# Query blocks moved within SBUF to their heads' places, and the samples' query-key product at the fourth pooling chunk

### What does this kernel compute?

```python
h = rmsnorm(x, g_mix_pre)
proj = jnp.einsum('ntd,de->nte', h, w_in)
u = proj[..., :POOL_WIDTH]                      # 1024
q, k, v = [proj[..., POOL_WIDTH + i*ATTN_WIDTH:POOL_WIDTH + (i+1)*ATTN_WIDTH].reshape(n, t, 8, 128)
           for i in range(3)]
q = rope(q, pos)                                # first 32 of 128 dimensions
k = rope(k, pos)
pool_out, pool_state = pool_mix(u, pool_prev, pos, w_pool, pool_scale)
if k_past is None:
    attn = dilated_attention_prompt(q, k, v)
else:
    attn = dilated_attention_sample(q, k, v, k_past, v_past)   # scores against the cache and the token's own key
mixed = jnp.concatenate([pool_out, attn.reshape(n, t, ATTN_WIDTH)], axis=-1)
x = x + rmsnorm(jnp.einsum('nte,ed->ntd', mixed, w_out), g_mix_post)
# then cross-attention into 256 memory tokens and a squared-ReLU MLP of 4 * 2048
```

### What was edited?

A query block goes from its staging buffer straight to its heads' partitions in `qT` by SBUF-to-SBUF transfers: 8 transfers of 16 partitions for each of the two rotary blocks, 2 transfers for each of the other six, 28 in all in place of 8 stores and 4 reads. The scratch, the reads and their flags are gone; whoever waited for them waits for all the moves. `prod` is computed ahead of the windows of chunk index 3 instead of index 1. VectorE waits for all moves at index 2, ahead of the first map's copies.

```diff
-        self.q_d = nc.dram_tensor("q_scr", [1024, NT], BF16).ap()
...
@@ pe_sample_scores
         if s == 0:
-            pe.wait_ge(*self.d_qa(2))
-            pe.wait_ge(*self.d_qb())
+            for i in range(8):
+                pe.wait_ge(*self.d_qm[i % 3](i, self.q_parts(i) - 1))
@@ act_queries
             if i >= 3:
-                act.wait_ge(*self.d_qo[i % 3](i - 3))
+                act.wait_ge(*self.d_qm[i % 3](i - 3, self.q_parts(i - 3) - 1))
@@ dve_pool
-            if k == 1:
+            if k == 3:
 
                 dve.wait_ge(*self.d_kt("m", 2))
-                dve.wait_ge(*self.d_qa(2))
-                dve.wait_ge(*self.d_qb())
                 dve.tensor_tensor(out=self.prod[:, :, :], in0=self.qT[:, :, 1024:1028], in1=self.kT[:, :, 2048:2052], op=ALU.mult).then_inc(self.sdv.up("prod"), 1)
             if k == 2:
                 for kk in range(46, 52):
                     dve.wait_ge(*self.d_ko[kk % 6](kk))
-                for i in range(5, 8):
-                    dve.wait_ge(*self.d_qo[i % 3](i))
+                for i in range(8):
+                    dve.wait_ge(*self.d_qm[i % 3](i, self.q_parts(i) - 1))
@@ the moves
+    def q_rows(self, i):
+        if i < 2:
+            return [(16 * h, 16 * h + 16, h, 16 * i) for h in range(8)]
+        out = []
+        a = 128 * (i - 2)
+        while a < 128 * (i - 1):
+            b = min(128 * (i - 1), (a // 96 + 1) * 96)
+            out.append((a - 128 * (i - 2), b - 128 * (i - 2), a // 96, 32 + a % 96))
+            a = b
+        return out
...
     def sp_q(self, i):
...
-        sp.dma_start(out=self.q_d[i * 128:(i + 1) * 128, :], in_=self.qst[i % 3][:, :]).then_inc(self.d_qo[i % 3].up(i), 16)
+        for k, (lo, hi, h, d) in enumerate(self.q_rows(i)):
+            sp.dma_start(out=self.qT[d:d + hi - lo, h, :], in_=self.qst[i % 3][lo:hi, :]).then_inc(self.d_qm[i % 3].up(i, k), 16)
@@ sp_queries
-        self.sp_q(0)
-        self.sp_q(1)
...
-        for i in range(2):
-            sp.wait_ge(*self.d_qo[i](i))
-            sp.dma_start(out=self.qT[16 * i:16 * i + 16, :, :], in_=self.q_d[128 * i:128 * (i + 1), :].rearrange("(h d) t -> d h t", d=16)).then_inc(self.d_qa.up(i), 16)
-        for i in range(2, 5):
+        for i in range(8):
             self.sp_q(i)
-        for i in range(2, 5):
-            sp.wait_ge(*self.d_qo[i % 3](i))
-        sp.dma_start(out=self.qT[32:128, 0:4, :], in_=self.q_d[256:640, :].rearrange("(h d) t -> d h t", d=96)).then_inc(self.d_qa.up(2), 16)
-        for i in range(5, 8):
-            self.sp_q(i)
-        for i in range(5, 8):
-            sp.wait_ge(*self.d_qo[i % 3](i))
-        sp.dma_start(out=self.qT[32:128, 4:8, :], in_=self.q_d[640:1024, :].rearrange("(h d) t -> d h t", d=96)).then_inc(self.d_qb.up(), 16)
         self.sp_keys()
```

More of the change, by code:

```diff
@@ L559, in flags @@
         self.d_wp = dma("w_pool"); self.d_sp = dma("pool_state_in")
-        self.d_kp = dma("k_in_earlier"); self.d_kt = dma("k_in"); self.d_qa = dma("q_in_first"); self.d_qb = dma("q_in_rest")
+        self.d_kp = dma("k_in_earlier"); self.d_kt = dma("k_in");
         self.d_v = [dma("v_in%d" % i) for i in range(4)]
@@ L573, in flags @@
         self.d_vo = [dma("v_out%d" % i) for i in range(3)]; self.d_vb = [dma("v_scratch%d" % i) for i in range(4)]
-        self.d_vs = dma("v_sample_out"); self.d_po = dma("pool_state_out"); self.d_qo = [dma("q_out%d" % i) for i in range(3)]
+        self.d_vs = dma("v_sample_out"); self.d_po = dma("pool_state_out"); self.d_qm = [dma("q_moved%d" % i) for i in range(3)]
         self.d_x1 = [dma("x1_out%d" % i) for i in range(4)]; self.d_x2 = [dma("x2_out%d" % i) for i in range(4)]
@@ L2066, in sp_pool, with q_parts @@
         sp.dma_start(out=self.o_pool, in_=self.upo[:, :, :].rearrange("p c k -> p (c k)")).then_inc(self.d_po.up(4), 16)
+    def q_rows(self, i):
[8 more added lines that the diff above has]
+        return out
+    def q_parts(self, i):
+        return len(self.q_rows(i))
     def sp_q(self, i):
```

### What does the profiler show before the change?

One profiled execution on the slowest core, in us unless ns is written; L12 is line 12 of the kernel. 1 busy time (PEld: TensorE's weight loads), 2 busy tenths in 40 slices (PEclk: granted clock), 3 DMA queues, 4 the chain that ended last, 5 costly groups with the idle time before them and its releaser, 6 DMA issues.

```text
span 1811.6 us, 32125 instructions; the slowest of 8 cores (1787.8 to 1811.6 us)
## 1 busy us (share of the span) xinstructions
PE 1628.2 (90%) x11936; PEld 1114.7 (62%) x11952; DVE 673.1 (37%) x1372; ACT 533.6 (29%) x1016; POOL 69.8 (4%) x138
## 2 busy tenths in 40 slices
PE   4599999985699998866779999999999999999994
PEld 1256565553488887754456666666666666666663
DVE  2212331115544154654410554334553335531157
ACT  2123321110166346546445111221112221123221
POOL 1000000101001000000000000000000000000000
PEclk9799999997899999988889999999999999999997
DMA  9934586996997553489554433424424334244345
GB/s 221 181 96 154 163 163 159 182 172 111 162 229 144 97 157 120 113 178 200 145 94 94 94 68 73 94 53 88 85 57 94 67 74 94 53 88 82 99 119 168
DMA packets 101671, 221.26 MB, mean 122 GB/s; under 512 B 10384, under 2 KB 72336, under 8 KB 96912
## 3 DMA queue, kind: packets, MB, share of 16 engines
q0 software_dynamic: 17488, 111.87, 35.1%
q1 hardware_dynamic: 84032, 107.33, 21.0%
HBM read 287.60 MB, written 43.44 MB: 183 GB/s over the span
## 4 chain that ended last, share of the span: by engine, by line
PE 79%; DMA 9%; DVE 6%; ACT 3%; issue 2%; SPq 0%; ACTq 0%; POOL 0%; DVEq 0%; POOLq 0%
PE bank L1027 24%; PE bank L1058 20%; PE bank L665 7%; PE bank L857 6%; PE bank L652 5%; PE bank L1072 4%; PE bank L742 3%; PE bank L812 2%; PE bank L637 2%; DMA wall<-w_in_l 2%; DMA vbufA<-v_scr 2%; DMA q_scr<-qst 2%; PE bank L827 2%; DMA xr<-xm_r 2%; PE bank L833 1%
## 5 line engine op out<-in xcount | busy, mean ns | idle before, releaser
L1027 PE MATMUL bank<-mixed,w 128*128 128x384 bf16 (+1 forms) x3072 | 454.6, 310 | 18.0 <-DVE mixed L1724 18.0
L1027 PEld LDWEIGHTS bank<-mixed,w 128*128 128x128 bf16 x3072 | 300.8, 98 | 167.1 <-issue 21.1
L1058 PE MATMUL bank<-hid,w 128*128 128x384 bf16 (+1 forms) x2496 | 364.7, 308 | 0.0
L1058 PEld LDWEIGHTS bank<-hid,w 128*128 128x128 bf16 x2496 | 243.3, 97 | 119.3
L1817 DVE TENSOR_TENSOR YA<-YA,bank 128x384 f32<-128x384 f32 (+1 forms) x288 | 138.7, 509 | 409.3 <-PE bank L1058 399.8
L1450 ACT ACTIVATE rl<-bank 128x384 f32<-128x384 f32 (+1 forms) x192 | 87.6, 456 | 585.5 <-PE bank L1027 585.4
L652 PE MATMUL bank<-hT,wall 128*128 128x384 bf16 (+2 forms) x832 | 133.0, 319 | 29.6 <-DVE hT L1513 16.0
L1817 DVE TENSOR_TENSOR YB<-YB,bank 128x384 f32<-128x384 f32 (+1 forms) x288 | 138.3, 509 | 28.5 <-PE bank L1058 19.5
L652 PEld LDWEIGHTS bank<-hT,wall 128*128 128x128 bf16 x832 | 82.4, 100 | 78.0 <-issue 44.9
L857 PE MATMUL bank<-mixed,wo 128*128 128x256 bf16 (+1 forms) x1024 | 119.3, 276 | 3.2 <-DVE mixed L1682 3.2
L665 PE MATMUL bank<-wall,hT 128*128 128x512 bf16 x544 | 120.4, 383 | 0.0
(11 more groups left out here) (153 smaller groups left out, 1237.0 us busy)
## 6 DMA issues: line engine op xcount, KB each, us to landing
w<-w_ff_l POOLq DMA_DIRECT2D x30, 2048.0 KB, 14.7
wall<-w_in_l POOLq DMA_DIRECT2D x32, 512.0 KB, 20.4
x_scr<-Y SPq DMA_DIRECT2D x24, 512.0 KB, 6.9
wo<-w_out_l POOLq DMA_DIRECT2D x16, 512.0 KB, 16.0
x<-xp SPq DMA_DIRECT2D x8, 768.0 KB, 11.1
x<-xm SPq DMA_DIRECT2D x8, 768.0 KB, 9.9
xr<-xm_r SPq DMA_DIRECT2D x12, 512.0 KB, 6.0
xr<-x_scr SPq DMA_DIRECT2D x12, 512.0 KB, 8.4
```

Of the source, the lines that this page charges most:

```text
L1027: m = pe.matmul(out=bk[:, 0:hi - lo], lhsT=w[:, ft, c, :], rhs=self.mixed[:, c, lo:hi], start=(c == 0), stop=(c == 15))
L1058: m = pe.matmul(out=bk[:, 0:hi - lo], lhsT=self.w2[k % 4][:, cc, dc * 128:(dc + 1) * 128], rhs=self.hid[j % 3][:, cc, lo:hi], start=(cc == ...
```

### How long did it take before?

| | kernel before |
|---|---|
| time, median of 3 runs | 1811.86 us (1809.95 to 1813.53) |
| profiled execution: time / span of its slowest core | 1812.66 us / 1811.6 us |
| spans of the 8 cores | 1787.8 to 1811.6 us |
| TensorE matmul busy | 1628.2 us (90%) |
| TensorE weight load busy | 1114.7 us (62%) |
| VectorE / ScalarE / GpSimd busy | 673.1 / 533.6 / 69.8 us |
| chain that ended last | TensorE 79%, DMA 9%, VectorE 6%, ScalarE 3% |
| of it, the store of `qst` to `q_scr` | 2% |
| granted TensorE clock, mean of the core | 0.960 |

### What was predicted before the run?

DMA was taken as the limit. About 24.7 us of TensorE idle removed, about 4 us of waiting added, net of a faster map about 23 us left: 1790 us, range 1783 to 1803.

### What happened to the run time?

The edit saved 1.0% of the run time.

The changed kernel takes 1791.1 us, the median of 4 runs (1789.62 to 1794.02), against 1810.9 us of the kernel before (1808.52 to 1813.53, 4 runs): the ratio is 0.9896 with a 95% interval of 0.9874 to 0.9917, so 15 to 23 us less. Some executions of any of these kernels fall into a slower state, in which one die's clock is lower; every time and ratio here is of the others. The profiled execution took 1791.95 us, and its slowest core, now core 6, spans 1790.9 us (granted clock 0.967, the median of each die). TensorE is busy for 1629.0 us, as before: what went is idle time.

A forecast was written before the change was run, and what follows sets the result against it.

The forecast's parts named there:

- a faster map after the shorter stall: TensorE's first pooling map and following matmuls ran slow after idling: 12 map matmuls took 3.58 us, 1.74 later; a little gained.
- The wait removed: TensorE's first pooling map, idle 25.5 us before its start at 426.88, can start near 402, about 24.7 us earlier.
- Removed: the read-back, and `prod` from the front of the second windows.: VectorE's second windows no longer follow `prod`, which waited 24.7 us for the last query read-back; their input was evicted by 394.7.
- The wait given back: `prod` now stands behind VectorE's third windows, some 5.8 us; TensorE waits about 4 us at the first sample scores.
- What limits this is DMA: its share is 1.0.: DMA share 1.0 until 401, 0.98 to 427; without scratch writes some 2.1 MB less, 12 us at 182 GB/s.
- Issued at 380.5, it should land between 392 and 408; up to 6 us may come back there.: The last move of the queries, which the map's copies now wait for; up to 6 us may be lost again.
- Everything behind the stall: The values load (29.81 us), then attention, follow TensorE's progress and so move with it.
- The strongest way to the other side: 28 smaller moves crawl behind GpSimd's loads, landing near 435; ScalarE waits for buffers, TensorE stands still longer: 1820 us.

### Why was the prediction right in its sum, and which steps of it missed?

The prediction was 1790 us, from about 24.7 us of stall removed and about 4 us given back at the samples' scores, with a faster map after the shorter stall: 23 us net, of which it kept 22. The kernel took 1791.1 us. The main cause of the outcome: the last transfer of the query blocks lands some 19 us sooner after its issue, because the bytes that used to stand ahead of it in SyncE's queue are gone, and no read-back follows it. It landed 10.6 us after its issue instead of 29.7 us, with 9.0 us more for the read-back before. That this backlog is the cause is shown by one edit: with as many bytes put back into SyncE's queue as copies that nobody waits for, the last transfer took 29.5 us again and the stretch from the first query matmul to the first prompt score went from 144.3 back to 154.6 us. TensorE's wait ahead of the first pooling map fell from 25.5 to 1.2 us, and that stretch from 163.5 to 144.3 us (medians of the cores).

The wait removed. The prediction said that the map would start as soon as VectorE can make the windows, with its 24.7 us wait gone. It did: 1.2 us of TensorE's wait are left. The stretch has lost 19.1 us net.

"Removed: the read-back, and `prod` from the front of the second windows." The prediction counted both as what frees VectorE. The second half of this step missed. With the moves kept and `prod` put back at the second windows, it waited for no move, TensorE had no wait for it, and the stretch was 137.7 us instead of 144.3; that kernel took 1787.5 to 1792.2 us in its three runs, beside 1796.5 to 1798.1 us in four runs of the changed kernel on the same chip, and its stretch is shorter on every core. With the scratch kept and `prod` alone moved, the kernel still gained 0.6% (ratio 0.9922 to 0.9966), but through turning one 25.5 us wait of TensorE into one of 11.6 us for the last store and one of 3.5 us for the read-back. So the new place of `prod` helped while the queries arrived late; beside the moves it is a loss of 6.6 us.

The wait given back. VectorE was to be late with `prod`, and TensorE to wait about 4 us for it at the samples' scores. That was right, 4.27 us on the trace. What it brings with it was left out: the clock was granted at 0.50 (1.2 GHz) behind it, and 16 matmuls took 5.12 us on the slowest core (3.99 to 5.12 us on the eight), where the kernel with the moves and `prod` at its old place needs 2.60. The prediction had seen this effect behind the long stall and counted it only as a gain. These 1.4 to 2.5 us are of the size of the difference between the forecast saving of some 22 us and the measured 19.8, which is itself within the interval of 15 to 23. That the sum came so near is in part luck: it held back about 1 us for a late last move, which cost nothing, and left out the half-clock matmuls, which cost more.

"What limits this is DMA: its share is 1.0." This step missed. The prediction expected the scratch writes that are gone, 2.1 MB, to take 12 us off the phase because the engines are full. With the bytes of the scratch put back as copies from HBM to HBM that nobody waits for, the landing of the last move (the last transfer of a query block to its heads) and the time depended on where in the queues they stood. In SyncE's queue, between the moves, the last move took 29.5 us and the stretch 154.6 us. The same copies in ScalarE's queue, or in SyncE's queue behind the last move, left it at 9.0 and 10.8 us and the stretch at 144.5 and 144.4 us, while the DMA engines were full in both, with a share of 1.07 and 1.04 from 380 to 390 us. What decided was the backlog ahead of the last move in its own queue. Bytes in the other queue were not free: with them there the 28 moves took 11.1 us (median of one core) instead of 7.4, but the last two, issued from 383 us on, took 6.8 and 9.0 us. The rows that point to it were there before the change. In the view of transfers of the kernel before, core 0, 325 to 460 us:

```profile
q0 software_dynamic: 3695, 13.50, 68.1%
q1 hardware_dynamic: 3776, 7.11, 21.0%
...
mixed<-q_scr SPq DMA_DIRECT2D x2, 771.0 KB, 13.3
```

GpSimd's queue (q0), which loads weights and caches, had 68.1% of the 16 engines' time, and SyncE's (q1) 21.0%; and the first read-back of 771 KB was issued at 375.2, just ahead of the last three stores. A queue with such a share needs long for a large backlog. The share alone does not make a transfer late: SyncE's queue has 16.3% from 345 to 388 us in the changed kernel, and its last move lands in 10.6 us. How the engines divide their time among queues, and whether it is the bytes ahead or their packets that count, was not isolated. The Trainium skill, in "DMA: Bandwidth & Descriptors", section "Queues, rings and completion order", says that each engine takes turns between the queues and takes the descriptors of one queue in order. The 29.5 us behind copies in the same queue and the 9.0 us beside copies in another agree with it. The Trainium skill, in "DMA: Bandwidth & Descriptors", section "Issuing engines are not separate DMA queues", says that starting transfers on several engines only saves the time to issue them; here it changed when a given transfer landed, 9.0 instead of 29.5 us, and the measurement decides.

"Issued at 380.5, it should land between 392 and 408; up to 6 us may come back there." That is 11.5 to 27.5 us from issue to landing. It took 10.6 us (9.3 to 11.2 on the cores), sooner than the whole range, and nothing waited for it: `prod` was computed some 20 us after it had landed. Nor did the second sample's cache load come late: TensorE has no wait for it in the trace.

Everything behind the stall was to move with it. It did: from the first prompt score to the output projection 101 to 109 us pass on the cores before and 101 to 108 after.

The strongest way to the other side, 1820 us, had the 28 smaller moves crawl behind GpSimd's loads, and ScalarE waiting for its staging buffers. The moves did not crawl (7.4 us in the median, 12.4 at most, on the slowest core). ScalarE did wait, 10.4 us after the change and 30.8 us with the bytes put back in SyncE's queue, and TensorE did not stand still in the query matmuls for it, but for 0.3 us on one core in the latter. In that kernel it was the map's copies, waiting for the last move, that held TensorE up.

### What carries over to other kernels?

Where a transfer is waited for, look first at what stands ahead of it in its own queue, and at that queue's share of the engines beside the others'; put bytes that nobody waits for behind it or in another queue. A full DMA share does not by itself mean that fewer bytes make the kernel faster. When a producer becomes early enough, try its consumer back at its old place: a consumer that was put late to hide a wait can become the wait itself, and here a TensorE wait of 4.27 us cost another 1.4 to 2.5 us in half-clock matmuls.

### What did the runs show of the hardware that was not expected?

With 2.1 MB of extra copies from HBM to HBM in flight over the same 45 us, a 192.8 KB move took 29.5 us from issue to landing when the copies shared its queue, 9.0 us when they were in ScalarE's queue, and 10.6 us without any (on the eight cores 28.7 to 30.5, 9.0 to 11.2, and 9.3 to 11.2). With the copies in ScalarE's queue, GpSimd's cache loads, issued in the same 45 us, took longer to land, 54.7 us (median of two, view of transfers, 341 to 385 us, core 1) against 33.4 us in the changed kernel (345 to 388 us, core 6); no engine waited for them. Most of that comes with the bytes and not with the second queue: with the copies in SyncE's queue it was 48.9 us (341 to 386 us, core 5, on another chip). Of the kernel with ScalarE's copies:

```profile
q_scr<-cache_k ACTq DMA_DIRECT2D x8, 257.0 KB, 11.9
Kc<-cache_k POOLq DMA_DIRECT2D x2, 768.0 KB, 54.7
```

of the kernel with the copies in SyncE's queue:

```profile
Kc<-cache_k POOLq DMA_DIRECT2D x2, 768.0 KB, 48.9
```

and of the changed kernel:

```profile
q0 software_dynamic: 2309, 6.87, 92.5%
q1 hardware_dynamic: 1263, 1.78, 16.3%
...
Kc<-cache_k POOLq DMA_DIRECT2D x2, 768.0 KB, 33.4
```

The loads of GpSimd's queue pay for the extra bytes, and not all of them have slack: with the copies in ScalarE's queue TensorE waited 1.5 and 3.9 us on two of the cores for the weights of the pooling map.
